# A depthwise convolution on TensorE with 16-channel blocks that make even and odd tokens at once

### Which function is being tuned?

```python
h = rms_norm(x, pre_norm_g)
p = h @ w_in + b_in                       # 2048 -> 5376 columns
q, k, v, g_attn, glu_val, glu_gate, g_conv = split(p)
attn = SlidingWindowGQA_with_sinks(partial_rope(q), partial_rope(k), v) * silu(g_attn)
# conformer_conv, 1024 channels:
h = glu_val * sigmoid(glu_gate)
h = causal_depthwise_conv(h, w_dw, taps=31) + b_dw
h = silu(layer_norm(h, ln_g, ln_b))       # over the 1024 channels
conv = (h @ w_pw + b_pw) * silu(g_conv)
y = concat([attn, conv]) @ w_out + b_out
out = x + rms_norm(y, post_norm_g)
```

### What was edited?

A matmul now sums 8 shifted copies of 16 channels, and its 32 output columns are 16 channels times two phases, even and odd tokens. A bank takes 4 steps of 4 column groups in place of 8, and there are still two banks for a chunk. The GLU tile is stored with even and odd tokens in two halves, and comes back in 8 loads. The bank's rows are (channel, phase), so ScalarE writes them with the bias to a raw tile and SyncE brings them to channel rows with two transfers a chunk; squares and sums of a chunk follow one chunk later. One more gate product (four) stands ahead of the means and one less (four) behind them. The means, the normalised values and the pointwise product keep even and odd tokens apart, and the last step writes them interleaved. All banks of the output projection now need both halves of the pointwise product at their sixteenth step.

```diff
             def conv_taps(s, c, h):
...
-                for m in range(8):
-                    o = t2 * 512 + 1 + 4 * m
-                    for g in range(4):
-                        mm = e.matmul(out=bank[by][32 * g:32 * (g + 1), :], lhsT=diag[c % 2][:, m, g, :],
-                                      rhs=rs[:, g, o:o + 512], start=(m == 0), stop=(m == 7), tile_position=(0, 32 * g))
+                for m in range(4):
+                    for q in range(4):
+                        g = 4 * h + q
+                        mm = e.matmul(out=bank[by][32 * q:32 * (q + 1), :],
+                                      lhsT=diag[c % 2][:, m, g, :, :].rearrange("p c h -> p (c h)"),
+                                      rhs=rs[:, g, 4 * m:4 * m + 512], start=(m == 0), stop=(m == 3), tile_position=(0, 32 * q))
...
             def glu_mult(s, c, gi):
-                e.scalar_tensor_tensor(out=hglu[c % 2][:, h0:h0 + n], in0=ub[i % 2][:, 0:n], scalar=1.0, in1=vb[i % 2][:, 0:n],
+                e.scalar_tensor_tensor(out=hglu[c % 2][:, :, h0 // 2:(h0 + n) // 2].rearrange("p h i -> p i h"),
+                                       in0=ub[i % 2][:, 0:n].rearrange("p (i h) -> p i h", h=2), scalar=1.0,
+                                       in1=vb[i % 2][:, 0:n].rearrange("p (i h) -> p i h", h=2),
...
             # SyncE, chunk c: the loads back, and the transfers to channel rows
-                    for i in range(4):
-                        e.dma_start(out=rs[32 * i:32 * (i + 1), :, 0:HW - i],
-                                    in_=scr[c % 2].rearrange("(g p) n -> p g n", p=32)[:, :, i:HW]).then_inc(l_rs, 16)
+                    rows = scr[c % 2].rearrange("(g p) n -> p g n", p=16)
+                    for i in range(8):
+                        o = i % 2 * HP + i // 2 + 1
+                        e.dma_start(out=rs[16 * i:16 * (i + 1), :, :], in_=rows[:, :, o:o + RW]).then_inc(l_rs, 16)
                     weights_turn(s, 2 * c + 1)
+                    if c > 0:
+                        conv_rows(s, c - 1)
+            def conv_rows(s, c):
+                w = 8 * s + c
+                e.wait_ge(a_cv, 2 * w + 2)
+                if w >= 1:
+                    e.wait_ge(l_y, 32 * w)
+                for h in range(2):
+                    e.dma_start(out=yrow[c][64 * h:64 * (h + 1), :], in_=raw[c][h]).then_inc(l_y, 16)
...
             # ScalarE, chunk c
                     if c > 0:
-                        conv_out(s, c - 1, 0)
-                        conv_out(s, c - 1, 1)
+                        conv_out(s, c - 1)
+                    if c > 1:
+                        conv_squares(s, c - 2)
...
             # TensorE: the gates around the means
                 conv_gates(s, 2)
                 tick(s, 36)
+                conv_gates(s, 3)
...
             def layer_norm(s):
-                for c in range(3, 8):
+                for c in range(4, 8):
                     conv_gates(s, c)
```

More of the change, by code:

```diff
@@ L29 @@
 HW = 32 + SUP
+HP = HW // 2
+RW = HP - 4
 C_BGLUV = 0
@@ L35 @@
 C_BDW = 32
[L36 to L42, removed]
+C_LNG = 48
+C_LNB = 56
+C_BPW = 64
+C_SINK = 72
+C_FLAG = 88
+C_INVF = 89
+C_ID = 97
 NCA = C_ID + 128
@@ L48 @@
 C_WDW = C_MADD + 128
-C_EYE4 = C_WDW + 8 * 32
-NCP = C_EYE4 + 32
+C_EYE = C_WDW + 8 * 64
+NCP = C_EYE + 16
 SEQ_A = """
@@ L131, in build_program @@
     with contextlib.ExitStack() as stack:
-        O_XT = 9216
+        O_XT = 9536
         O_MIX = O_XT + 36864
@@ L163, in __init__, with __call__ @@
                 self.end = end
-            def __call__(self, shape, dt, align=512):
+            def __call__(self, shape, dt, align=64):
                 self.p = (self.p + align - 1) // align * align
@@ L182, in build_program @@
         bgh = own([8], F32)
-        ones_f = own([128], F32)
+        ones_f = cpa[:, C_ID:C_ID + 128]
         cs = own([NTIL, 16], F32)
-        smb = [own([8], F32) for _ in range(4)]
+        smb = [own([8], F32) for _ in range(2)]
         sml = own([16], F32)
         smp = [own([8], F32) for _ in range(4)]
-        tail = own([8, 32], BF16)
+        tail = own([8, 2, 16], BF16)
         kvt = own([3, 128], BF16)
@@ L208, in build_program @@
         V = mk(O_KV + 4608, [9, 2, 64], BF16)
-        yT = [[mk(O_Y + c * 4096 + h * 2048, [512], F32) for h in range(2)] for c in range(8)]
+        yrow = [mk(O_Y + c * 4096, [1024], F32) for c in range(8)]
+        yT = [[yrow[c][:, h * 512:(h + 1) * 512] for h in range(2)] for c in range(8)]
         zT = [mk(O_Z + c * 2048, [SUP], BF16) for c in range(8)]
         GA = mk(O_Z, [8, SUP], BF16)
-        rs = mk(O_CV, [4, HW], BF16)
-        hglu = [mk(O_CV + 8704 + i * 2560, [HW], BF16) for i in range(2)]
-        diag = [mk(O_CV + 13824 + i * 2048, [8, 4, 32], BF16) for i in range(2)]
+        rs = mk(O_CV, [8, RW], BF16)
+        hglu = [mk(O_CV + 8384 + i * 2112, [2, HP], BF16) for i in range(2)]
+        diag = [mk(O_CV + 12608 + i * 2048, [4, 8, 16, 2], BF16) for i in range(2)]
+        raw = [[mk(O_Y + c * 4096 + h * 2048, [512], F32) for h in range(2)] for c in range(1, 8)]
+        raw.append([mk(O_CV + 8384 + h * 2112, [512], F32) for h in range(2)])
         pos_i = mk(O_CV, [NTIL], I32)
@@ L289, in build_program @@
         l_scr = [sem("l_scr%d" % i) for i in range(2)]
-        l_rs, l_cp = sem("l_rs"), sem("l_cp")
+        l_rs, l_cp, l_y = sem("l_rs"), sem("l_cp"), sem("l_y")
         l_out = [sem("l_out%d" % i) for i in range(3)]
@@ L646, in out_projection @@
                                 e.wait_ge(v_o, 16 * (s + 1))
[L647 to L650, removed]
+                                e.wait_ge(v_mix, 16 * s + 14)
                             at_y += 1
@@ L661, in out_projection @@
                                 met.add(n)
+                                if at_y == 1 and k == 15:
+                                    e.wait_ge(v_mix, 16 * s + 16)
                                 rhs = WO[n] if n < 2 else WBUF[3 - n]
@@ L807, in glu_group, with conv_out, conv_squares @@
                     exps(s, 2 * c + gi // 2, 1)
[L809 to L817, removed]
+            def conv_out(s, c):
+                if c == 7:
+                    e.wait_ge(g_tail, 8 * s + 8)
+                for h in range(2):
+                    i = 16 * s + 2 * c + h
+                    e.wait_ge(m_cv, i + 1)
+                    e.activation(out=raw[c][h], in_=bank[bank_of["cv", i]], func=AF.Identity,
+                                 bias=cp(C_BDW + 2 * c + h, C_BDW + 2 * c + h + 1)).then_inc(a_cv, 1)
+            def conv_squares(s, c):
+                e.wait_ge(l_y, 32 * (8 * s + c + 1))
+                for t2 in range(2):
+                    if c > 1:
+                        e.wait_ge(g_qs, 14 * s + 2 * (c - 2) + t2 + 1)
+                    e.activation(out=qsum[t2] if c == 0 else sq[t2], in_=yT[c][t2], func=AF.Square).then_inc(a_sq, 1)
             def conv_gates(s, c):
@@ L838, in glu_attention @@
                     if c > 0:
-                        conv_out(s, c - 1, 0)
-                        conv_out(s, c - 1, 1)
+                        conv_out(s, c - 1)
+                    if c > 1:
+                        conv_squares(s, c - 2)
                 conv_gates(s, 0)
+                conv_squares(s, 6)
                 conv_gates(s, 1)
-                conv_out(s, 7, 0)
-                conv_out(s, 7, 1)
+                conv_out(s, 7)
+                conv_squares(s, 7)
                 conv_gates(s, 2)
+                conv_gates(s, 3)
             def layer_norm(s):
@@ L855, in layer_norm @@
                 ln_out(s, 1)
-                for c in range(3, 8):
+                for c in range(4, 8):
                     conv_gates(s, c)
-                    for c_ in ((2, 3), (4, 5), (6,), (7,), ())[c - 3]:
+                    for c_ in ((2, 3), (4, 5), (6, 7), ())[c - 4]:
                         ln_out(s, c_)
@@ L869, in out_projection @@
                         fins += 1
-                        sm = smb[2 + j % 2]
+                        sm = smb[j % 2]
                         e.wait_ge(v_y, 32 * s + at_y)
@@ L881, in out_projection @@
                     elif st[0] == "LAST":
-                        sm = smb[2 + st[1] % 2]
+                        sm = smb[st[1] % 2]
                         for n in range(4):
@@ L1117, in build_taps @@
                 e.tensor_tensor(
-                    out=diag[c % 2], in0=cp(C_EYE4, C_EYE4 + 32).unsqueeze(1).unsqueeze(1).broadcast_to([128, 8, 4, 32]),
-                    in1=cp(C_WDW + c * 32, C_WDW + (c + 1) * 32).rearrange("p (m g) -> p m g", g=4).unsqueeze(3)
-                    .broadcast_to([128, 8, 4, 32]), op=ALU.mult).then_inc(v_dg, 1)
+                    out=diag[c % 2].rearrange("p m g c h -> p (m g) c h"),
+                    in0=cp(C_EYE, C_EYE + 16).unsqueeze(1).unsqueeze(3).broadcast_to([128, 32, 16, 2]),
+                    in1=cp(C_WDW + c * 64, C_WDW + (c + 1) * 64).rearrange("p (n h) -> p n h", h=2).unsqueeze(2)
```

(38 more changed lines are left out.)

12 lines of the change are left out of this document (6 added, 6 removed).

### Where does the old version spend its time?

The page is one execution under the profiler, slowest core; times in us unless marked ns, Lnnn a source line. Parts: engine busy times, 40 slices in busy tenths (PEclk is TensorE's granted clock), DMA queues, the critical chain, the costliest instruction groups (busy, mean ns, idle before and its releaser), DMA issues.

```text
span 1050.2 us, 17881 instructions; the slowest of 8 cores (1035.7 to 1050.2 us)
## 1 busy us (share of the span) xinstructions
PE 1005.3 (96%) x6682; PEld 532.7 (51%) x6682; DVE 534.3 (51%) x921; ACT 383.8 (37%) x999; POOL 214.1 (20%) x216
## 2 busy tenths in 40 slices
PE   5899999999899999999999999999999999999996
PEld 3785445555455444444444744456566544444443
DVE  5475203567658294257545640045787729433334
ACT  4441113554545352055311212255655635302112
POOL 1170000344436300000000000013464440000000
PEclk9899999999989999999999999999999999999999
DMA  9977544699998989977599413368889976983444
GB/s 229 267 128 126 100 81 81 147 185 179 160 211 165 205 164 161 229 183 193 96 144 186 81 20 71 72 145 156 216 186 202 211 169 140 188 170 61 81 70 111
DMA packets 68405, 156.73 MB, mean 149 GB/s; under 512 B 45681, under 2 KB 46065, under 8 KB 57969
## 3 DMA queue, kind: packets, MB, share of 16 engines
q0 software_dynamic: 8928, 80.74, 45.0%
q1 hardware_dynamic: 59394, 74.85, 28.6%
HBM read 188.99 MB, written 36.83 MB: 215 GB/s over the span
## 4 chain that ended last, share of the span: by engine, by line
PE 81%; DMA 9%; DVE 4%; ACT 2%; issue 1%; SPq 1%; POOL 1%; DVEq 0%; ACTq 0%; POOLq 0%
PE psum L663 17%; PE psum L582 11%; PE psum L494 11%; PE psum L511 9%; PE psum L516 9%; PE psum L387 5%; PE psum L528 5%; DMA arena<-x_ext 4%; PE psum L634 3%; DMA arena<-w_out 3%; PE psum L366 2%; PE psum L447 2%; PE psum L384 2%; PE psum L562 1%; DMA arena<-scr 1%; PE psum L545 1%
## 5 line engine op out<-in xcount | busy, mean ns | idle before, releaser
L663 PE MATMUL psum<-arena 128*128 128x512 bf16 x1024 | 222.6, 379 | 0.0
L663 PEld LDWEIGHTS psum<-arena 128*128 128x128 bf16 x1024 | 99.9, 98 | 118.9
L511 PE MATMUL psum<-arena 128*128 128x352 bf16 (+1 forms) x768 | 122.7, 314 | 0.0
L516 PE MATMUL psum<-arena 128*128 128x352 bf16 (+1 forms) x768 | 120.7, 310 | 0.0
L582 PE MATMUL psum<-arena 128*128 128x512 bf16 x512 | 111.5, 379 | 0.0
L494 PE MATMUL psum<-arena 128*128 128x512 bf16 x512 | 111.0, 379 | 0.0
L782 ACT ACTIVATE arena<-psum,arena 128x128 f32<-128x128 f32 x256 | 91.1, 380 | 29.2 <-DVE arena L1063 29.2
L511 PEld LDWEIGHTS psum<-arena 128*128 128x128 bf16 x768 | 73.1, 99 | 42.4 <-issue 6.7
L1055 DVE COPY_PREDICATED psum<-arena,psum 128x1024 f32<-128x1024 uint16 x32 | 38.7, 1209 | 109.8 <-PE psum L545 109.8
L516 PEld LDWEIGHTS psum<-arena 128*128 128x128 bf16 x768 | 75.1, 98 | 37.8
L1181 DVE TENSOR_TENSOR arena<-psum,arena 128x512 f32<-128x512 f32 x64 | 43.5, 688 | 82.9 <-PE psum L663 71.7
(11 more groups left out here) (132 smaller groups left out, 1217.7 us busy)
## 6 DMA issues: line engine op xcount, KB each, us to landing
arena<-w_in POOLq DMA_DIRECT2D x12, 2048.0 KB, 16.0
arena<-x_ext SPq DMA_DIRECT2D x18, 1024.0 KB, 11.7
arena<-w_in POOLq DMA_DIRECT2D x15, 1024.0 KB, 9.9
out<-arena POOLq DMA_DIRECT2D x15, 1024.0 KB, 8.6
arena<-w_out POOLq DMA_DIRECT2D x6, 2048.0 KB, 21.5
scr<-arena SPq DMA_DIRECT2D x16, 264.0 KB, 3.9
arena<-scr SPq DMA_DIRECT2D x16, 264.0 KB, 3.8
arena<-scr SPq DMA_DIRECT2D x16, 263.8 KB, 4.8
```

The source lines that it names most:

```text
L511: mm = e.matmul(out=bank[bv][:, 0:n], lhsT=wbuf[:, k, o:o + 128], rhs=XT[s][:, k, st:st + n], start=(k == 0), stop=(k == 15))
L516: mm = e.matmul(out=bank[bg][:, 0:n], lhsT=wbuf[:, k, o + 128:o + 256], rhs=XT[s][:, k, st:st + n], start=(k == 0), stop=(k == 15))
L663: mm = e.matmul(out=bank[b], lhsT=MIX[:, k, j * 128:(j + 1) * 128], rhs=rhs[:, k, :], start=(k == 0), stop=(k == 15))
```

### How long did it take before?

| what | value |
|---|---|
| time, median of 3 runs (lowest, highest) | 1052.13 us (1051.13, 1098.25) |
| the profiled execution's own time | 1051.74 us |
| its span on the slowest core | 1050.2 us |
| PE busy | 1005.3 us, 96% |
| DVE, ACT, POOL busy | 51%, 37%, 20% |
| share of PE in the chain that ended last | 81% |
| convolution matmuls (L528): 1024, busy together | 60.4 us, 389 ns each |
| DMA queue of SyncE and ScalarE: packets, moved | 59394, 74.85 MB |

### Faster or slower?

Slower: a run takes 8.7% more time than it did.

The changed kernel takes 1143.1 us (median of 4 runs, 1142.06 to 1144.68) against 1052.21 us; the ratio is 1.087, with a 95% interval of 1.085 to 1.089. It is slower by 91 us, where 1047 us were forecast. Some executions of a kernel run longer because the cores of one die show a lower granted clock; the comparisons here leave those out.

A forecast was written before the change was run, and what follows sets the result against it. The prediction took the kernel as bound by TensorE (PE, 96% busy) almost throughout. Its terms, 29 - 14 - 4 - 6, gave a gain of about 5 us from 1052 us: 1047 us, range 1034 to 1057.

The forecast's parts named there:

- The saving: Convolution on TensorE: 32 matmuls a chunk in place of 64, 1.83 us instead of 3.65; 29 us gained over 16 chunks.
- The transfers to channel rows lie off the path: SyncE's row transfers cost nothing: their readers come a chunk later, and the fourth gate product covers the last.
- The masks: Values matmuls behind the convolution: TensorE arrives early and waits some 1 us for VectorE's masked weights in 14 chunks, 14 us lost.
- The loads: GLU tile loads back: eight take about 3.4 us to issue against 1.72 for four; about 6 us more waiting.
- strongest way to a slower time: Eight 16-partition loads beside 8 MB of new transfers land late, 2.5 us in each of 16 chunks: about 1087 us.
- LayerNorm: Pointwise product behind the means: a gate product of about 7 us moves ahead, slack becomes waits, about 4 us in both super-tiles.

### Why was the prediction wrong?

**The main cause.** The kernel went from 1052 to 1143 us, and 62 of these 91 us hang on two additions that the prediction gave no price; they hold up the stages in which GLU, attention and convolution are interleaved, one behind the other. One is VectorE's GLU write, which now alternates between the even and the odd half at every element: 1782 ns in place of 520, 48 times. The other is the two transfers a chunk that bring the convolution's rows to channel order, 256 KB each, on the same SyncE queue as the store and the loads of the GLU tile. With the write made whole alone the kernel took 1131 us, with the row transfers cut to one row of 2 KB each alone 1116 us, with both 1081 us. Of the 62 us some 23 appear only when both are gone. With the write alone repaired, TensorE's waits for the masks (VectorE's masked attention weights, which the values matmuls need) fell from 16.6 to 3.1 us, and those for the loads back of the GLU tile rose from 41.8 to 54.4; with the row transfers alone cut, the waits for the loads fell to 0.2 us and those for the masks rose to 49.

**The saving: right.** The prediction took half of the 60.4 us of convolution matmuls away, 29 us. With the row transfers cut and the loads on time the 512 matmuls took 30.5 us.

**"The transfers to channel rows lie off the path": the step that failed.** The prediction set these transfers at nothing because their readers come a chunk later. They do, but the transfers share a queue with the store of the GLU tile, for which the next chunk's loads wait. In one chunk of the trace the packets of the row transfers ran from 255.3 to 260.3 us and the store, issued at 257.14, had its own packets run only from 264.5 to 265.3. Over all chunks the store landed in 9.1 us (median) in place of 3.9, and in 2.1 us once the row transfers were cut to one row of 2 KB each, with their place in the queue kept. And the squares that read the rows stand in ScalarE's program between two gate activations: ScalarE waited 14.6 us for one chunk's rows in one place, and the last convolution waited 12.1 us in two places for a bank that ScalarE had yet to free; with the row transfers cut that wait was gone. "A chunk later" was counted in work, not in the queue's order.

**The strided write: not in the sum at all.** The diff shows the rearranged output, and its price was taken as none. VectorE is busy half the time, but the masks behind a GLU group, and the store, stand behind this write; the prediction itself had put the masks on the path. The Trainium skill (Vector Engine (DVE) Microarchitecture Reference, section 5.2) reports, for 4-byte words, that an output that hops or steps at every element runs below the full rate, at 2.5 ns for a column at worst. Here the direction agrees and the measurement is larger: the writes of 352 columns took 1817 ns, 5.2 ns a column, against 525 ns, 1.5 ns a column, in one piece.

**The masks: right in kind, the number partly luck.** The prediction let the shorter convolution bring TensorE to the values some 1 us too early in 14 chunks, 14 us of waits. On the slowest core they were 16.6 us, but from 17 to 43 us over the eight cores, as masks and loads took turns; with both costs gone they were 8 to 18 us.

**The loads: far too small.** The prediction added 6 us because eight loads take longer to issue than four; the waits rose by 34.5 us on the slowest core. Eight short loads in the unchanged kernel cost only 5 us (1056 us), and with the row transfers cut alone the waits were at most 1.5 us on any core, although in that run the slow write also left the loads more time. The prediction had named late loads beside the new transfers as its strongest way to a slower time, 2.5 us in each of 16 chunks and 1087 us in all, with a chance of 0.06 for any time slower by over 2%. That way came true in kind and, on the slowest core, nearly in size; the masks, ScalarE's wait for the rows and the clock came on top.

**LayerNorm: right place, another wait.** The prediction moved one gate product ahead of the LayerNorm's means and forecast 4 us of waits at the pointwise product behind them. What came first was a bank: with one more gate product ahead of the means the rotation reached bank 2 two banks sooner, and gates waited 13.1 us, in four waits, most of it behind the means, for VectorE to read the last attention unit out of it. With the write whole, the row transfers cut and bank 2 taken last, the pointwise product did wait 6.2 us, near the forecast, but the whole time fell only from 1081 to 1078 us.

**The clock: not in the sum.** With TensorE waiting in most chunks its granted clock averaged 0.91 in the interleaved stages in place of 0.98 and 0.99, that is, part of the time at the lower of its levels, 1.2 GHz, in place of 2.4. The busy time, which should have fallen by 30 us, rose by 9.6: some 39 us of the slowdown are matmuls that run slower, 14.9 of them in the convolution itself. Waits of 81 us and these 39 us, less the 30 saved, are about the 91.

**What stays open.** With the write whole and the row transfers cut the kernel stays 30 us above the one before, and so some 60 us above what the saving alone would give. On TensorE (busy 997.9 of 1079.5 us) that is 37 us of waits and 23 us of slower matmuls, in the same account. No further edit recovered it. Taking bank 2 last gave 3 us within the error. Loads with packets of about 60 ns in place of 117 gave nothing. Loads with seven eighths of their bytes left out removed their waits (21 to 28 us) without a faster time, but the masks' waits grew and the last convolution waited 7 to 33 us, depending on the core, for rows that shared the DMA engines with a weight load of GpSimd, which that edit had made start earlier. The theory that the DMA engines' capacity binds what is left does not hold: at the same time in SyncE's queue as the kernel before (298 and 300 us) it was still 1079 us. That the rest lies in the order of the transfers in SyncE's queue and of the squares in ScalarE's program is argued from the waits, not shown; no run moved them to another place, and none gave the row transfers another queue.

### What carries over to other kernels?

A transfer whose reader comes late is not free when its queue also carries a transfer whose reader comes soon: follow what stands behind it in the queue, and what stands behind its reader in that engine's program. Price a changed access pattern of an elementwise instruction, even on an engine that is half idle, when a store or a mask waits for its end. Where a saving turns a busy TensorE into one that waits in most chunks, expect the clock to take some of it back (here 39 us against 30 saved). Where one wait is removed, look which one is next before its time is counted as gain, and what a transfer that is now earlier sets off: the weight load that started sooner held up the rows.

### What did the runs show of the hardware that was not expected?

- A bf16 output of VectorE that alternates between two halves of a tile, from f32 inputs, took 1817 ns for 352 columns; the same instruction with whole output runs and inputs read at every second element took 543 to 625 ns, nearly the 525 ns of the plain one.
- A load whose outermost dimension has 4 steps reported from 4 engines, one with 32 steps from all 16: the same bytes took the kernel to 1164 us in one order and to 1079 us in the other.
- Packets of about 1 KB took 117 ns with 16 partitions as the target of a load, about 78 ns with 32 (in the unchanged kernel), and about 60 ns with 128 partitions on all engines; from 117 to 60 ns the kernel's time did not change (1078 and 1079 us).
- With the row transfers in the queue SyncE also took longer to issue: 2.4 us (median) for the store of the GLU tile, against 0.36 us before and 0.36 us with the row transfers cut to one row of 2 KB each.
